# A new order of loads and copies in the front of a decoder layer, and its last output tile in two halves

## The diff under test

The loads of x: tiles 0 to 3 are asked for as before, tile 4 and all behind it only once tile 3 has landed, and the constants (tri, fimp, cwT, cbT) behind tile 15 instead of behind tile 4. GpSimd asks for weights wa 0 and 1 when tile 1 has landed (before: wa 0, 1 and 2 when tile 0 has), and for wa 2 when wa 1 has landed. All sixteen copies into hT are done by VectorE. In the tail the output projection signals each of its two banks, so the add of the first half starts while the second is computed; for the last tile the square is taken by halves, their sum reaches the root as its bias, and the last scaling and store are done by halves.

```diff
     s_po, s_xadd, s_fs, s_fq, s_fr, s_fo = [sem(n) for n in ("out_mm", "resid", "fmeansq", "frms", "frrms", "fout")]
+    s_half = sem("fmeansq_half")
...
                                    start=(k == 0), stop=(k == 7))
-        mm.then_inc(s_po, 1)
+            mm.then_inc(s_po, 1)
...
         scalar.activation(stat[:, 16 + tt:17 + tt], stat[:, tt:tt + 1], AF.Sqrt, bias=EPS).then_inc(s_rt, 1)
-
-    def act_hT(tt):
-        scalar.wait_ge(s_xT, tt + 1)
-        scalar.copy(hT[:, :, tt * 128:(tt + 1) * 128], psbf(0).rearrange("p (k t) -> p k t", k=8)).then_inc(s_hTe, 1)
...
         scalar.activation(stat[:, 111:112], ident[:, 0:1], AF.Sqrt)
-        for tt in range(4):
+        for tt in range(7):
             act_square(tt)
-            if tt == 2:
-                act_hT(0)
-        act_square(4)
-        act_hT(2)
-        act_square(5)
-        act_square(6)
         at = 0
...
                 at += 1
-                if tg < 3 and q % 2 == 0:
-                    act_hT(4 * tg + 4 + q)
                 if 4 * tg + q + 7 < 16:
...
         def mean_square(tt):
+            if tt == 15:
+                for hf in range(2):
+                    scalar.wait_ge(s_xadd, 2 * tt + hf + 1)
+                    scalar.activation(junk2[:, 512 * hf:512 * hf + 512], xr[tt % 4][:, 512 * hf:512 * hf + 512], AF.Square, scale=1.0 / 32,
+                                      accum_out=stat[:, 108 + hf:109 + hf]).then_inc(s_fs, 1)
+                scalar.wait_ge(s_fs, 17)
+                scalar.wait_ge(s_half, 1)
+                scalar.activation(stat[:, 85:86], stat[:, 109:110], AF.Sqrt, bias=stat[:, 110:111]).then_inc(s_fq, 1)
+                return
             scalar.wait_ge(s_xadd, 2 * tt + 2)
...
         vector.wait_ge(s_xT, tt + 1)
-        vector.tensor_copy(hT[:, :, tt * 128:(tt + 1) * 128], psbf(1).rearrange("p (k t) -> p k t", k=8)).then_inc(s_hTo, 1)
+        vector.tensor_copy(hT[:, :, tt * 128:(tt + 1) * 128], psbf(tt % 2).rearrange("p (k t) -> p k t", k=8)).then_inc((s_hTe, s_hTo)[tt % 2], 1)
...
         vector.wait_ge(l_nw, 16)
-        for tt in range(6):
-            dve_xn(tt)
-            if tt in (2, 4):
-                dve_hT(tt - 1)
+        dve_xn(0)
+        dve_hT(0)
+        dve_xn(1)
+        dve_xn(2)
+        dve_hT(1)
+        dve_xn(3)
+        dve_hT(2)
+        dve_xn(4)
+        dve_hT(3)
+        dve_xn(5)
         at = 0
...
                     dve_xn(4 * tg + q + 6)
-                if tg < 3 and q % 2:
+                if tg < 3:
                     dve_hT(4 * tg + 4 + q)
...
         banks = out_banks(tt)
-        vector.wait_ge(s_po, tt + 1)
         vector.wait_ge(l_xr[tt % 4], 16 * (tt // 4 + 1))
...
             cols = slice(hf * 512, (hf + 1) * 512)
+            vector.wait_ge(s_po, 2 * tt + hf + 1)
             vector.tensor_tensor(xr[tt % 4][:, cols], PS[banks[hf]][:, :], xr[tt % 4][:, cols], op=ALU.add).then_inc(s_xadd, 1)
+    def dve_last():
+        vector.wait_ge(s_fs, 16)
+        vector.tensor_scalar(stat[:, 110:111], stat[:, 108:109], EPS, None, op0=ALU.add).then_inc(s_half, 1)
+        vector.wait_ge(s_fq, 16)
+        vector.reciprocal(stat[:, 105:106], stat[:, 85:86]).then_inc(s_fr, 1)
+        vector.wait_ge(s_fr, 16)
+        vector.wait_ge(s_xadd, 32)
+        vector.wait_ge(t_out[1], 16 * 7)
+        for hf in range(2):
+            cols = slice(hf * 512, (hf + 1) * 512)
+            vector.scalar_tensor_tensor(out=os_[1][:, cols], in0=xr[3][:, cols], scalar=stat[:, 105:106], in1=fnw[:, cols],
+                                        op0=ALU.mult, op1=ALU.mult).then_inc(s_fo, 1)
...
             if it == 16:
-                vector.wait_ge(s_po, 8)
+                vector.wait_ge(s_po, 16)
             vector.tensor_tensor(mixs[tg % 2][:, c, :], sgs[p][0][:, :], sgs[p][1][:, :], op=ALU.add).then_inc(s_mix, 1)
...
                         dve_final(8 * half + i - 1)
-                dve_final(8 * half + 7)
+                if half:
+                    dve_last()
+                else:
+                    dve_final(7)
...
-        gpsimd.wait_ge(l_x[0], 16)
-        for i in range(3):
-            load_wa(i)
+        gpsimd.wait_ge(l_x[1], 16)
+        load_wa(0)
+        load_wa(1)
         gpsimd.memset(Q[64:96, 0:2, :], 0.0).then_inc(s_zero, 1)
...
             gpsimd.memset(V2[:, :, :, 64:65], 1.0).then_inc(s_zero, 1)
+        gpsimd.wait_ge(l_wa[1], 16)
+        load_wa(2)
...
         sync.dma_start(out=nwb[:, :], in_=dr["nw_b"]).then_inc(l_nw, 16)
-        for tt in range(1, 5):
+        for tt in range(1, 4):
+            load_x(tt)
+        sync.wait_ge(l_x[3], 16)
+        for tt in range(4, 16):
             load_x(tt)
...
         sync.dma_start(out=cbT[:, :], in_=dr["conv_bT"]).then_inc(l_cst, 16)
-        for tt in range(5, 16):
-            load_x(tt)
         sync.dma_start(out=KC[64:128, :, :], in_=dr["kaug_c"]).then_inc(l_kcvc, 16)
...
             sp_load_b(tg)
-        for tt in range(16):
+        for tt in range(15):
             store(tt)
...
                 load_x(tt + 4)
+        for hf in range(2):
+            cols = slice(hf * 512, (hf + 1) * 512)
+            sync.wait_ge(s_fo, 16 + hf)
+            sync.dma_start(out=ov[15][:, cols], in_=os_[1][:, cols]).then_inc(t_out[1], 16)
         for i in range(2):
-            sync.wait_ge(t_out[i], 16 * 8)
+            sync.wait_ge(t_out[i], 16 * (8 + i))
...
     pe_front(), pe_compress(dense_parts), pe_attention(dense_parts), pe_tail()
```

## What the kernel has to compute

```python
h = rmsnorm(x, norm_w)                      # x: 2048 x 1024 float32 on each core
proj = h @ w_in                             # 1024 x 10800
h_a, b_a, c_a, z_a, q, k_c, v_c, k_s, v_s, k_w, v_w, g_nsa, z_b, g_mix = split(proj)
y_a = short_conv_mixer(h_a, b_a, c_a, z_a, conv_w, conv_b) @ w_proj_a
kc, vc = compress_blocks(k_c), compress_blocks(v_c)       # needs all tokens
o_b = nsa_attention(q, kc, vc, k_s, v_s, k_w, v_w, sigmoid(g_nsa))
y_b = (o_b * silu(z_b)) @ w_proj_b
mixed = sigmoid(g_mix[0]) * y_a + sigmoid(g_mix[1]) * y_b
out = rmsnorm(x + mixed @ w_out, final_norm_w)
```

## The kernel as it stood

| | |
|---|---|
| time, median of 3 (lowest to highest) | 1156.53 us (1156.47 to 1156.68) |
| time of the profiled execution | 1155.73 us |
| its span (slowest core) | 1154.7 us |
| spans of the 8 cores | 1151.8 to 1154.7 us |
| mean granted TensorE clock of the cores | 0.994 to 0.996 |
| TensorE matmul busy | 1092.0 us, 95% |
| ScalarE, VectorE, GpSimd busy | 59%, 48%, 25% |
| chain that ended last | PE 89%, DVE 3%, issue 3%, ACT 2%, DMA 2% |

### One profiled run, no edit

How to read it: one execution, slowest core, us unless ns; L and a number is a source line. 1 busy time by engine, 2 the same in 40 slices (tenths; PEclk the granted TensorE clock), 3 DMA queues, 4 the chain that set the end, 5 groups by cost and what they waited for, 6 DMA issues and landing times.

```text
span 1154.7 us, 28214 instructions; the slowest of 8 cores (1151.8 to 1154.7 us)
## 1 busy us (share of the span) xinstructions
PE 1092.0 (95%) x9705; PEld 645.4 (56%) x9864; DVE 558.3 (48%) x1204; ACT 682.6 (59%) x1309; POOL 285.3 (25%) x335
## 2 busy tenths in 40 slices
PE   3898999999999999999999999999999999999997
PEld 1465666665666665666666565666564444444443
DVE  2745554544456454555554457555543232633236
ACT  3962677777766777767787776677772111321113
POOL 3200154150351513065325026360507000000000
PEclk9999999999999999999999999999999999999999
DMA  9961300003110200132020006302305942730006
GB/s 225 240 102 20 62 6 22 15 17 60 40 35 26 43 21 7 39 55 47 21 51 13 11 21 109 72 12 56 97 25 143 192 77 74 263 102 1 1 1 219
DMA packets 39350, 76.18 MB, mean 66 GB/s; under 512 B 4781, under 2 KB 24109, under 8 KB 38957
## 3 DMA queue, kind: packets, MB, share of 16 engines
q0 software_dynamic: 10224, 27.41, 14.7%
q1 hardware_dynamic: 28989, 46.95, 12.7%
HBM read 84.98 MB, written 16.78 MB: 88 GB/s over the span
## 4 chain that ended last, share of the span: by engine, by line
PE 89%; issue 3%; DVE 3%; ACT 2%; DMA 2%; SPq 1%; DVEq 0%; ACTq 0%
PE psb L663 19%; PE psb L478 19%; PE psb L560 14%; PE psb L586 9%; PE psb L431 8%; PE psb L452 5%; PE psb L636 5%; PE psb L440 2%; PE psb L563 2%; DMA s_xt<-x 2%; PE psb L550 1%; PE psb L580 1%; ACT s_Pb L768 1%; PE psb L565 1%; PE psb L533 1%
## 5 line engine op out<-in xcount | busy, mean ns | idle before, releaser
L768 ACT ACTIVATE s_Pb<-psb 128x512 bf16<-128x512 f32 (+1 forms) x864 | 462.5, 578 | 195.6 <-PE psb L563 106.9
L586 PEld LDWEIGHTS psb<-s_V,s_Pb 128*128 128x128 bf16 x3296 | 195.7, 98 | 130.2 <-issue 21.9
L478 PE MATMUL psb<-s_hT,s_wc 128*128 128x512 bf16 x983 | 255.1, 379 | 3.2
L586 PE MATMUL psb<-s_V,s_Pb 128*128 128x65 bf16 x3296 | 241.1, 193 | 11.4 <-ACT s_Pb L768 6.0
L560 PE MATMUL psb<-s_Q,s_KS 128*128 128x512 bf16 (+3 forms) x579 | 185.9, 344 | 0.0
L1067 POOL TENSOR_TENSOR s_prod<-s_O_st,s_coef 128x768 f32<-128x768 f32 x64 | 97.0, 1516 | 328.9 <-DVE s_coef L952 328.9
L478 PEld LDWEIGHTS psb<-s_hT,s_wc 128*128 128x128 bf16 x1024 | 95.2, 98 | 85.1 <-issue 1.8
L431 PE MATMUL psb<-s_hT,s_wa 128*128 128x512 bf16 x481 | 122.6, 386 | 9.4 <-DVE s_hT L879 7.4
L663 PE MATMUL psb<-s_hT,s_wt 128*128 128x512 bf16 x501 | 121.0, 382 | 2.8 <-DVE s_O_st L941 2.2
L560 PE MATMUL psb<-s_Q,s_KW 96*128 96x512 bf16 x448 | 118.4, 302 | 0.2 <-issue 0.2
L563 PE MATMUL psb<-s_tri,s_ident 128*128 128x128 bf16 x512 | 104.0, 220 | 2.2 <-DVE s_Q L839 1.9
(11 more groups left out here) (122 smaller groups left out, 1396.8 us busy)
## 6 DMA issues: line engine op xcount, KB each, us to landing
s_xt<-x SPq DMA_DIRECT2D x16, 512.0 KB, 19.3
s_wc<-w_conv POOLq DMA_DIRECT2D x32, 256.0 KB, 8.2
s_wt<-w_tail POOLq DMA_DIRECT2D x16, 512.0 KB, 19.3
s_xr<-x SPq DMA_DIRECT2D x16, 512.0 KB, 5.9
out<-s_os SPq DMA_DIRECT2D x16, 512.0 KB, 3.6
s_wa<-w_att POOLq DMA_DIRECT2D x14, 512.0 KB, 7.1
scr_a<-s_oas SPq DMA_DIRECT2D x32, 128.0 KB, 1.8
scr_b<-s_obs SPq DMA_DIRECT2D x16, 256.0 KB, 2.1
```

What stands on the lines that cost most here:

```text
L478: mm = tensor.matmul(bank[:, :], wc[s][:, k, :], hT[:, k, tcols(j.b)], start=(k == 0), stop=(k == 7))
L586: mm = tensor.matmul(acc[:, i * 65:(i + 1) * 65], P[:, at:at + 128], V2s[s.g % 2][:, p.kt, vb, :], start=(s.first and p.off == 0 and i == ...
L768: scalar.activation(P[:, 0:s.width], bank[:, 0:s.width], AF.Exp).then_inc(s_exp, 1)
```

## A guess before measuring

The prediction took TensorE to wait for tiles of x in the front and to be busy nearly without gaps behind it. Front 3.1 us (4.4 earlier, 1.3 growth) plus tail 0.7 gave 3.8 us: 1152.7 us, range 1150.6 to 1155.6.

## Measured

New time over old: 1.0043, so close to no change.

The changed kernel took 1162.15 us (median of seven executions, 1160.8 lowest) against 1156.53. Three executions of the changed kernel and one of the kernel before took over 1200 us, with a lower clock on one die, and the ratio, unlike the medians, leaves them out: it is 1.0043, interval 1.0029 to 1.0057, so the kernel is 5.0 us slower. The profiled execution took 1161.2 us, its span is 1160.2 us (core 0; the eight cores 1153.5 to 1160.2).

The account below looks back on a forecast made before the run.

Parts of the forecast that it names:

- The second quarter grows by 1.3 us.: Front, second quarter: it grows by 1.3 us, taken off the 4.4 us gained at its start.
- The third quarter stays TensorE's.: Front, third quarter: little scaling is left on VectorE, so TensorE sets its length; no loss was counted.
- Tile 4 lands near 18.5 us, tile 5 near 23, the first projection starts near 22.3.: Front, loads of x: with constants and third weight out of the way, first projection at 22.3 us instead of 24.0.
- That is 4.4 us earlier at the second quarter.: Front: the second quarter starts at 38.8 us instead of 43.2, 4.4 us earlier.
- The sum: Front, start of the second quarter: 22.3 + 3.6 + 12.3 + 0.6 = 38.8 us.
- In the tail 0.2 us at the last scaling and 0.5 at the store.: Tail: last scaling ends about 0.2 us earlier, the half-size last store saves some 0.5 us, 0.7 us in all.
- The rival that I named: Front and tail: weights hold tiles 4 and 5, copies cost 1.2 us in two quarters, tail nothing: 1158.9 us; slower: chance 0.09.

## Looking back

### Why the prediction was wrong

I forecast 3.8 us faster (1152.7 us); the kernel is 5.0 us slower (ratio 1.0043; medians 1162.15 against 1156.53 us).

**The main cause.** VectorE got the eight copies into hT that ScalarE had done. Two more of them stand in every quarter ahead of the last copy, which TensorE waits for and which stands behind the scaling of a later tile. So the last copy comes later, TensorE pauses longer before the quarter, and on every core its clock drops behind at least one of the two longer pauses. With this part of the change alone the kernel is 4.0 us slower (ratio 1.0035, interval 1.0022 to 1.0047). With the whole change, but each copy ahead of the scaling on VectorE's list, the loss is gone (ratio 0.9994, interval 0.9984 to 1.0004). VectorE does the same work there, so it costs nothing by itself; what costs is how late the last copy comes. In the kernel before that copy stood behind a scaling too, so the added work made it late, and a better place on the list made up for it.

**"The second quarter grows by 1.3 us."** Mechanism right, size short. VectorE's list did grow by the two copies, and on the three cores where the clock stayed up the quarter took 14.7 us instead of 13.5, close to the forecast. On the other five TensorE had paused 2.5 us before it (1.9 in the kernel before), the granted clock was 0.90 from 43 to 60 us, and it took 15.9 to 16.3 us; the mean is 15.6. With the copies alone eight matmuls behind such a pause took 3.36 us instead of 1.89 on core 6. But there the pause was 2.5 us on all eight cores, and only two of them ran slow in this quarter, so its length alone does not decide.

**"The third quarter stays TensorE's."** The step that left a term out. It is TensorE's indeed, and so it pays for the clock in full: behind a pause of 2.1 to 2.3 us (1.16 before) it took 20.7 us to the gates instead of 19.1 on seven of the eight cores; on the eighth, behind 1.96 us, it took 19.1 with the clock at 1.00. I had priced pauses by their own length. With the copies alone and eight unused matmuls put into each of the two pauses, VectorE's list untouched, the clock stayed at 1.00 from 43 to 80 us on all cores, and the kernel was 1.9 us slower than before instead of 4.0 (by the mean of the cores' spans 2.4 instead of 3.2). Of the two levels, 1.2 and 2.4 GHz, TensorE ran part of the time behind a pause at the lower one. The Trainium skill, TensorE: Matmul & The Clock Gate, Part 1: The HAM clock gate, says that the array is throttled when idle and that activity releases it; the traces here agree (1.89 against 3.36 us for eight matmuls, and the filled pause).

**"Tile 4 lands near 18.5 us, tile 5 near 23, the first projection starts near 22.3."** Wrong. Tile 4's square started at 24.3 on the mean of the cores (20.4 before), tile 5's at 25.9 (28.1 before), the first projection at 28.3 (24.5 before). I reckoned with the constants and the third weight off the wire, but not with the wait: tile 4 is asked for when tile 3 has landed (14.5 us on core 0), while two weights are already under way. On core 0 the wire then moved 131 GB/s from 14 to 20 us, with its DMA engines fully busy, against 207 GB/s in the same stretch of the same core before. (These are bytes as written; the weights are float32 in memory and bfloat16 where they land, so half of what is read.) The first quarter does not need tile 4 at all: TensorE waited 10.4 us on core 0 for the copy of tile 3, which stands behind the scaling of tile 4 on VectorE's list, and that order stayed as it was in every run, so what another place for that copy would give was not measured. With the new loads alone but without the wait, tile 4's square started at 17.1 us and the projections at 22.2, near the forecast.

**"That is 4.4 us earlier at the second quarter."** It began at 45.2 us, 2.3 later than before. The sum gave the first quarter 16.5 us and it took 16.9, so what was wrong is its start. Nor does an early tile 4 bring the gain. With the new loads alone the second quarter began 0.3 us later than before (43.2 against 42.9) and the kernel was 1.4 us slower. Without the wait for tile 3 it was the weights that TensorE waited for (2.57 and 5.26 us on core 6), the gates began at 76.5 us (75.4 before), and the kernel took as long as before (ratio 1.0003). The change moves bytes on a busy wire; it removes none that the front needs. The Trainium skill, DMA: Bandwidth & Descriptors, Queues, rings and completion order, says that each DMA engine goes round the queues that have work; no run here isolates that, but by it neither x nor the weights wait for the other to finish, as the trade seen here suggests.

**"In the tail 0.2 us at the last scaling and 0.5 at the store."** The addition that the last root needs stands behind the scaling of tile 14 (from 1154.41 for 1.28 us, then 1155.61), as forecast, but VectorE ended 4.8 us behind TensorE as before, so the scaling gave nothing; the store gave 0.6 us. With the tail alone the kernel was 0.6 us faster, which its interval (0.9985 to 1.0005) does not tell from nothing.

**The rival that I named** was tiles 4 and 5 as late as before, 1.2 us for the added copies in each of two quarters and nothing from the tail, 1158.9 us. It had the right sign and the copies in it; it lacked the clock, and tile 4 coming still later than before.

The parts, each measured alone, add up: 1.4 us for the loads, 4.0 for the copies, less 0.6 for the tail, 4.8 us of 5.0. Each of them is uncertain by 1 to 1.5 us.

### What to carry to other kernels

Before work moves to the engine whose list ends last at a hand-over (here VectorE, before each quarter), look at the order on that list: what TensorE waits for goes ahead of what it needs only later. Price a pause of TensorE that grows not only by its length but also by the clock behind it. And on a wire that is full, a load that comes earlier makes another late: add up all that the stage waits for before counting a gain.

### What was not expected of the hardware

A part of what the front loses comes back, on some cores. Before, all eight cores have a drop of the granted clock between 95 and 160 us (0.95 to 0.97 over that stretch). In the changed kernel three of eight have none, and those took 1066.2 us from the gates to the last matmul, against 1070.8 on the four cores at 0.95. Cores 0 and 1 of the changed kernel:

```profile
95.00:160.00 65.00, 58.90 (x606) 38.82 (x611) 32.95 (x96) 33.03 (x63) 11.77 (x15) 0.95 0.20 37
```

```profile
95.00:160.00 65.00, 60.00 (x639) 39.64 (x637) 36.27 (x100) 35.64 (x68) 15.55 (x19) 1.00 0.21 37
```

Core 0 had the span of 1160.2 us, core 1 of 1154.4. With the copies alone six of eight cores had no such drop; the two that had it, at 1158.4 and 1158.9 us, set the time. So the mean span grew less than the front (4.2 against 5.9 us), while the slowest core shows nearly all of it. Which cores have the drop there differs from one kernel to the next; what decides it was not tried.
